# Block preparation in two steps and a block sooner, LayerNorm in halves, and a split V Wo product in a hybrid decoder layer

**Profiler page.** The page is one execution under the profiler, slowest core; times in us unless marked ns, Lnnn a source line. Parts: engine busy times, 40 slices in busy tenths (PEclk is TensorE's granted clock), DMA queues, the critical chain, the costliest instruction groups (busy, mean ns, idle before and its releaser), DMA issues.

```text
span 937.6 us, 13151 instructions; the slowest of 8 cores (927.4 to 937.6 us)
## 1 busy us (share of the span) xinstructions
PE 864.8 (92%) x4859; PEld 437.9 (47%) x4936; DVE 390.1 (42%) x498; ACT 307.8 (33%) x551; POOL 132.9 (14%) x289
## 2 busy tenths in 40 slices
PE   2899998799899789889999999999999999999996
PEld 1756443346484344444444444444444444444443
DVE  2477646427615657767642212332123321222213
ACT  2332344432633467676343101232012330111111
POOL 3211114102103122232121000000010000100000
PEclk9999999899999899999999999999999999999999
DMA  9696046475857147576789002310013101120011
GB/s 194 151 193 141 1 138 199 113 195 93 163 82 210 28 66 196 139 177 161 179 207 208 14 6 84 112 46 23 24 66 113 48 20 45 45 91 0 1 45 67
DMA packets 25311, 95.85 MB, mean 102 GB/s; under 512 B 2944, under 2 KB 3072, under 8 KB 24480
## 3 DMA queue, kind: packets, MB, share of 16 engines
q0 software_dynamic: 7776, 33.03, 21.7%
q1 hardware_dynamic: 17472, 61.97, 19.6%
HBM read 107.05 MB, written 20.97 MB: 137 GB/s over the span
## 4 chain that ended last, share of the span: by engine, by line
PE 74%; DVE 9%; ACT 6%; issue 4%; DMA 3%; POOL 3%; DVEq 0%; SPq 0%; POOLq 0%; ACTq 0%
PE pp L372 72%; ACT t L352 6%; DVE t L365 4%; DMA t<-x 3%; PE pp L431 2%; DVE t L355 2%; POOL t L355 1%; DVE t L972 1%; DVE t L359 1%; POOL t L359 1%; DVE t L603 1%; DVE t L369 0%; POOL t L375 0%; DVEq L187 0%; SPq L375 0%
## 5 line engine op out<-in xcount | busy, mean ns | idle before, releaser
L372 PE MATMUL pp<-t,t 128*128 128x512 bf16 (+3 forms) x4195 | 828.4, 356 | 13.2 <-DVE t L365 3.4
L372 PEld LDWEIGHTS pp<-t,t 128*128 128x128 bf16 (+1 forms) x4272 | 398.3, 99 | 418.9 <-issue 23.4
L352 ACT ACTIVATE t<-pp 128x512 f32<-128x512 f32 (+6 forms) x233 | 179.5, 777 | 525.9 <-PE pp L372 480.3
L355 DVE TENSOR_TENSOR t<-pp,t 128x512 bf16<-128x512 f32 (+2 forms) x124 | 91.6, 743 | 222.3 <-PE pp L372 196.0
L365 DVE SCALAR_TENSOR_TENSOR t<-pp,t,t 128x1024 f32<-128x1024 f32 (+1 forms) x49 | 61.8, 1261 | 152.4 <-POOL t L355 152.1
L359 POOL TENSOR_SCALAR t<-t 128x1 f32<-128x1 f32 (+2 forms) x100 | 30.1, 301 | 655.9 <-ACT t L352 644.9
L431 PE MATMUL pp<-t,t 128*128 128x128 bf16 (+1 forms) x664 | 51.6, 222 | 52.1 <-DVE t L365 30.5
L365 DVE SCALAR_TENSOR_TENSOR t<-t,t,t 128x1024 bf16<-128x1024 f32 (+2 forms) x51 | 65.3, 1283 | 72.4 <-POOL t L355 57.4
L431 PEld LDWEIGHTS pp<-t,t 128*128 128x128 bf16 (+1 forms) x664 | 42.3, 99 | 72.7 <-issue 63.6
L355 DVE TENSOR_TENSOR t<-t,t 128x1024 f32<-128x1024 f32 (+3 forms) x58 | 72.7, 1257 | 5.9 <-DVE t L365 5.5
L355 POOL TENSOR_TENSOR t<-t,t 128x1 f32<-128x1 f32 (+2 forms) x101 | 60.6, 600 | 15.3 <-ACT t L352 0.4
(11 more groups left out here) (26 smaller groups left out, 66.2 us busy)
## 6 DMA issues: line engine op xcount, KB each, us to landing
t<-x SPq DMA_DIRECT2D x68, 512.0 KB, 6.1
x<-t SPq DMA_DIRECT2D x24, 512.0 KB, 4.1
t<-w_gu POOLq DMA_DIRECT2D x22, 512.0 KB, 6.2
out<-t SPq DMA_DIRECT2D x15, 512.0 KB, 2.8
t<-w_dn POOLq DMA_DIRECT2D x6, 768.0 KB, 15.5
t<-gains SPq DMA_DIRECT2D x6, 512.0 KB, 10.5
t<-w_ing POOLq DMA_DIRECT2D x8, 256.0 KB, 17.0
t<-w_inc POOLq DMA_DIRECT2D x4, 512.0 KB, 10.9
```

What stands on the lines that cost most here:

```text
L352: S.op("act", lambda e: e.activation(out=out, in_=in_, func=func, **kw), reads, writes)
L355: S.op(eng, lambda e: e.tensor_tensor(out=out, in0=in0, in1=in1, op=op), reads, writes)
L372: S.op("pe", lambda e: e.matmul(out, lhsT=lhsT, rhs=rhs, start=start, stop=stop), reads, writes, signal)
```

**Starting point.**

| | before |
|---|---|
| time, median of 3 runs | 938.98 us (938.87 to 943.34) |
| the profiled execution's own time | 939.12 us |
| its span on the slowest core (core 6) | 937.6 us |
| spans of the cores | 927.4 to 937.6 us |
| TensorE matmul busy | 864.8 us (92%) |
| VectorE busy | 390.1 us (42%) |
| ScalarE busy | 307.8 us (33%) |
| GpSimd busy | 132.9 us (14%) |

**Computes.**

```python
def parallel_conv_mixer(h, ...):
    u = jnp.einsum("bsd,dc->bsc", h, w_mix_in)                 # 1024 -> 2560 columns
    b_a, c_a, v_a, glu_v, glu_g = jnp.split(u, ...)            # 5 x 512
    y_a = b_a * causal_dwconv(c_a * v_a, conv_a_w)             # 3 taps
    z = causal_dwconv(glu_v * jax.nn.sigmoid(glu_g), conv_b_w) + conv_b_b   # 31 taps
    y_b = jax.nn.silu(layernorm(z, ln_b_g, ln_b_b))
    return jnp.einsum("bsc,cd->bsd", jnp.concatenate([y_a, y_b], -1), w_mix_out)

def memory_cross_attention(h, mem_n, w_q, w_k, w_v, w_o):      # 4 heads of 256
    q, k, v = ...
    p = jax.nn.softmax(jnp.einsum("bshd,bmhd->bhsm", q, k) * (256 ** -0.5), axis=-1)
    return jnp.einsum("bse,ed->bsd", jnp.einsum("bhsm,bmhd->bshd", p, v).reshape(...), w_o)

x = x + rmsnorm(parallel_conv_mixer(rmsnorm(x, mix_pre_g), ...), mix_post_g)
x = x + rmsnorm(memory_cross_attention(rmsnorm(x, xa_pre_g), rmsnorm(mem, mem_norm_g), ...), xa_post_g)
x = x + rmsnorm(swiglu_ffn(rmsnorm(x, ffn_pre_g), ...), ffn_post_g)   # hidden 2816
```

**Modification.**

- The first output stage loads the next half's blocks 0 to 3 at other steps, takes their squares at steps 3, 5 and 7 and scales them a step later; the loads of blocks 4 to 7 stand before the last stores of the stage instead of inside the GLU loop.
- LayerNorm's inverse root, bias and normalization run on rows 0 to 3 and 4 to 7 separately. The memory blocks' transposes (`fill_t`) move ahead of the last channel product, and their buffer `hmT` lies elsewhere.
- The halo products move behind the last GLU block; two GLU parts swap their halves, and the copies in `z_t` swap engines.
- In the second output stage, three blocks of attention input are prepared instead of two, and the first two are transposed there; the exponential's table is loaded at its last step.
- Of eight V Wo products, five stay ahead of the attention loop and three go into its step 1. In the loop preparation and transposes run a block further ahead, and the feed-forward input's blocks 2 and 3 are prepared a step sooner.

```diff
-        hmT = gbuf([128, 8, NMEM], BF16, Z0 + 16640, ["hmT0", "hmT1"], "hmT")
+        hmT = gbuf([128, 8, NMEM], BF16, C0 + 16384, ["hmT0", "hmT1"], "hmT")
...
-                copy_on("act" if q % 2 else "dve", zp[:, q * 8:(q + 1) * 8, HT:HT + TAU],
+                copy_on("dve" if q % 2 else "act", zp[:, q * 8:(q + 1) * 8, HT:HT + TAU],
...
-        def ln_norm():
-            for r in range(P):
-                act(zc[:, r, :], zc[:, r, :], AF.Identity, zck + ["lns"], ["zr%d" % r],
+        def ln_norm(r0, r1):
+            for r in range(r0, r1):
+                act(zc[:, r, :], zc[:, r, :], AF.Identity, zck + ["lr%d" % r0], ["zr%d" % r],
                     scale=lns[:, 64 + r:65 + r], bias=lns[:, 72 + r:73 + r])
...
             cv_unit(t, 0, (lambda h: build_wc(4 + h)) if t == 0 else None)
+            if t == 0:
+                halo_zp()
             z_t(t)
...
             cv_unit(t, 2, lambda h: ln_stats(0, 4) if h == 0 else None)
+            ln_rstd(0, 4)
             b_unit(0)
+            ln_bias(0, 4)
             ln_stats(4, 8)
-            ln_rstd()
+            ln_norm(0, 4)
+            ln_rstd(4, 8)
             b_unit(1)
-            ln_bias()
+            ln_bias(4, 8)
             conv_a(2)
-            cv_unit(t, 3)
-            ln_norm()
+            fill_t()
+            cv_unit(t, 3, lambda h: ln_norm(4, 8) if h == 0 else None)
             b_unit(2)
             n_t(0, 2)
             conv_a(3)
             b_unit(3)
             n_t(2, 4)
-            fill_t()
...
-        glu_part([(3, 0), (3, 1), (0, 2), (1, 2)])
+        glu_part([(0, 2), (1, 2), (3, 0), (3, 1)])
...
-        halo_z()()
-        halo_expand()
         build_wc(0)
...
         build_wc(2)
+        halo_z()()
+        halo_expand()
         build_wc(3)
-        halo_zp()
...
-        def pn(b):
-            hp[b] = px2(px1(xn[b]), xn[b])
+        def pn1(b):
+            pt1[b] = px1(xn[b])
+
+        def pn2(b):
+            hp[b] = px2(pt1[b], xn[b])

         def ex0(b):
-            if b in (1, 3, 5, 7):
-                xn[b // 2] = load_x(x_d[8 + b // 2])
+            if b in (0, 2, 5, 6):
+                i = {0: 0, 2: 1, 5: 2, 6: 3}[b]
+                xn[i] = load_x(x_d[8 + i])
             if b in (3, 5, 7):
-                pn(b // 2 - 1)
-            if b in (5, 6):
-                t_x(b - 5, hp[b - 5], "act")
+                pn1((b - 3) // 2)
+            if b in (4, 6):
+                pn2((b - 4) // 2)
+            if b in (6, 7):
+                t_x(b - 6, hp[b - 6], "act")

         out_stage(0, ex0)
+        for b in range(4, 8):
+            xn[b] = load_x(x_d[8 + b])
         flush()
+        pn2(2)
         for b in range(8):
-            if b + 4 < 8:
-                xn[b + 4] = load_x(x_d[8 + b + 4])
             if b + 3 < 8:
...
-            if b in (4, 6):
-                i = b // 2 - 2
+            if b in (2, 4, 6):
+                i = b // 2 - 1
                 xa[i] = xres[i]
                 pre_a(i)
-                sca_a(i)
+            if b in (3, 5, 7):
+                sca_a(b // 2 - 1)
+            if b in (6, 7):
+                t_a(b - 6)
+            if b == 7:
+                act(epsc[:, 0:1], epsc[:, 1:2], AF.Exp, ["epsc"], ["epsd"])
...
-        t_a(0)
-        b_mm(0, 8)
+        b_mm(0, 5)
...
-            if i + 1 < NB:
-                t_a(i + 1)
             if i >= 3:
                 po[i - 3][1]()
             if i < NB:
                 sc_mm(i)
                 sc_max(i)
-            if i + 2 < NB:
-                pre_a(i + 2)
+            if i + 3 < NB:
+                pre_a(i + 3)
             if i < NB:
                 sc_exp(i)
+            if i == 1:
+                b_mm(5, 8)
             if 1 <= i <= NB:
                 t_p(i - 1)
+            if i + 2 < NB:
+                t_a(i + 2)
             if i >= 3:
                 po[i - 3][2]()
-            if i + 2 < NB:
-                sca_a(i + 2)
+            if i + 3 < NB:
+                sca_a(i + 3)
...
-            if i in (4, 6, 8, 9):
-                k = {4: 0, 6: 1, 8: 2, 9: 3}[i]
+            if i in (4, 6, 7, 8):
+                k = {4: 0, 6: 1, 7: 2, 8: 3}[i]
                 x3[k] = xa[k]
                 h3p[k] = prep3(k)
```

More of the change, by code:

```diff
@@ L606, in ln_stats, with ln_rstd, ln_bias @@
                      ["lns"], ["lns"])
-        def ln_rstd():
+        def ln_rstd(r0, r1):
             mv = lns[:, 48:64].rearrange("p (r k) -> p r k", k=2)
-            ts("pool", lns[:, 64:72], mv[:, :, 1], LN_EPS, None, ADD, None, ["lns"], ["lns"])
-            tt("pool", lns[:, 64:72], lns[:, 64:72], epsc[:, 1:2].broadcast_to([128, 8]), POW, ["lns", "epsc"], ["lns"])
-        def ln_bias():
-            mv = lns[:, 48:64].rearrange("p (r k) -> p r k", k=2)
-            stt(lns[:, 72:80], mv[:, :, 0], -1.0, lns[:, 64:72], MUL, MUL, ["lns"], ["lns"])
-        def ln_norm():
-            for r in range(P):
-                act(zc[:, r, :], zc[:, r, :], AF.Identity, zck + ["lns"], ["zr%d" % r],
+            k = "lr%d" % r0
+            ts("pool", lns[:, 64 + r0:64 + r1], mv[:, r0:r1, 1], LN_EPS, None, ADD, None, ["lns"], [k])
+            tt("pool", lns[:, 64 + r0:64 + r1], lns[:, 64 + r0:64 + r1], epsc[:, 1:2].broadcast_to([128, r1 - r0]), POW,
+               [k, "epsc"], [k])
+        def ln_bias(r0, r1):
+            mv = lns[:, 48:64].rearrange("p (r k) -> p r k", k=2)
+            k = "lr%d" % r0
+            stt(lns[:, 72 + r0:72 + r1], mv[:, r0:r1, 0], -1.0, lns[:, 64 + r0:64 + r1], MUL, MUL, ["lns", k], [k])
+        def ln_norm(r0, r1):
+            for r in range(r0, r1):
+                act(zc[:, r, :], zc[:, r, :], AF.Identity, zck + ["lr%d" % r0], ["zr%d" % r],
                     scale=lns[:, 64 + r:65 + r], bias=lns[:, 72 + r:73 + r])
@@ L925, in ex1, with t_a @@
                 gload()
-            if b in (4, 6):
-                i = b // 2 - 2
+            if b in (2, 4, 6):
+                i = b // 2 - 1
                 xa[i] = xres[i]
                 pre_a(i)
-                sca_a(i)
+            if b in (3, 5, 7):
[4 more added lines that the diff above has]
+                act(epsc[:, 0:1], epsc[:, 1:2], AF.Exp, ["epsc"], ["epsd"])
+        def t_a(i):
+            s = i % 2
+            t8(hst[hq[i]], "hs%d" % hq[i], h2T[:, s, :, :], ["h2T%d" % s], "act")
         tset[0] = [0]
@@ L936, in build_program @@
         dma("sp", "G2", G2[:], gain_d[GN_FFPRE], [], ["G2"])
-        def t_a(i):
-            s = i % 2
-            t8(hst[hq[i]], "hs%d" % hq[i], h2T[:, s, :, :], ["h2T%d" % s], "act")
         def b_mm(r0, r1):
@@ L1018, in build_program @@
             flush()
-            if 8 <= i + 4 < NB:
-                load_a(i + 4)
+            if 8 <= i + 5 < NB:
+                load_a(i + 5)
             if 1 <= i <= NB:
@@ L1031, in build_program @@
                 sc_max(i)
-            if i + 2 < NB:
-                pre_a(i + 2)
+            if i + 3 < NB:
+                pre_a(i + 3)
             if i < NB:
                 sc_exp(i)
+            if i == 1:
+                b_mm(5, 8)
             if 1 <= i <= NB:
                 t_p(i - 1)
+            if i + 2 < NB:
+                t_a(i + 2)
             if i >= 3:
                 po[i - 3][2]()
-            if i + 2 < NB:
-                sca_a(i + 2)
+            if i + 3 < NB:
+                sca_a(i + 3)
             if 2 <= i < NB + 2:
                 po[i - 2] = attn_out(i - 2, xa[i - 2])
-            if i in (4, 6, 8, 9):
-                k = {4: 0, 6: 1, 8: 2, 9: 3}[i]
+            if i in (4, 6, 7, 8):
+                k = {4: 0, 6: 1, 7: 2, 8: 3}[i]
                 x3[k] = xa[k]
                 h3p[k] = prep3(k)
-            if i in (5, 7, 9, 10):
-                k = {5: 0, 7: 1, 9: 2, 10: 3}[i]
+            if i in (5, 7, 8, 9):
+                k = {5: 0, 7: 1, 8: 2, 9: 3}[i]
                 t_3(k, h3p[k], "act")
```

**Forecast.** TensorE, busy 92% of the span, was taken to bound the kernel through waits for block preparation and the clock behind them. 8.5 + 2.5 + 6 + 5 + 2 = 24 us, 20 kept, gave 919 us, range 912 to 928.

**Outcome.** Run time went down by 1.4%.

The kernel takes 927.94 us (median; 927.61 to 928.54) against 938.92 us before (938.54 to 943.34): 0.986 of it, 95% interval 0.9837 to 0.9883. The forecast was 919 us, range 912 to 928. Executions in which one die was disturbed are left out throughout. Since the time is that of the slowest of eight cores, the median core of an execution is given beside it: 923.3 to 924.3 us after, 932.7 to 937.6 before.

What follows compares the result with a forecast made beforehand.

Steps and rivals of the forecast that it cites:

- The first output stage: End of that stage: three transposes wait 10.6 us in all; 8.5 us come off, 2 stay, and the clock gives 2.5.
- the late load of block 4: First output stage: the load leaves SyncE's in-order queue only at 165.95, behind the stores, causing the longest wait, 6.19 us.
- Mixing stages: Seven ScalarE waits, 3.9 us, go almost whole; with the memory blocks' other wait, halo steps and clock, 6 us gained.
- Attention: the step that failed: Attention: of 14.9 us of waits on VectorE scalings 5 us come off; exponential-normalize chain and feed-forward preparation keep theirs.
- The clock: It falls behind each idle stretch; its return gives 2.5 us at the first output stage, 2 at the start of attention.
- The counted-on loss: Of 24 us only 20 kept: freed transposes partly meet the next wait, delayed V Wo products waiting for an exponential.
- the feared one: Added ScalarE and VectorE work stalls TensorE at each second-output-stage block, split V Wo products wait: about 945 us; slower 0.04.

**Why the prediction was only partly right.**

**The main cause.** The change made the kernel 11.0 us faster (938.92 to 927.94 us) because it removes idle time of TensorE ahead of attention: the third score product starts 19.05 us sooner. It did not gain more because the new order inside the attention loop lengthened the loop from 122.2 to 131.0 us. Four times the softmax normalization queued on VectorE behind the scaling of a feed-forward block that still waited for its inverse root, and TensorE waited 10.9 us for it instead of 6.1, with the clock falling behind (0.95 of full speed granted over the loop instead of 0.99). Moving that scaling alone behind the normalization brought the loop to 124.7 us. The forecast range of 912 to 928 us holds the result only at its edge: two of four executions took 928.2 and 928.5 us. About half of the forecast gain came, 11 of 20 us.

**The first output stage: mechanism right, sizes too large.** The forecast took 8.5 us of waits off and gave 2.5 us for the clock, with the late load of block 4 as the cause of the longest wait. From the beginning of this stage to the last input transposes of the next half the kernel gained 6.9 us. The waits of the stage went from a core median of 9.7 to 3.4 us; the one left, 3.4 us for block 2's scaling behind the last post-norm, was forecast at 2. That leaves about 0.6 us for the clock: behind the wait that is left, 16 products take 5.30 us on the slowest core, where they take 3.62 at full clock. The place of the load explains less than was argued: with only the loads put back behind the stores the long wait came back on three cores of eight. With only the one-step preparation put back it stayed away. Each part covers for the other.

**Mixing stages: mechanism right, size too small.** 6 us were forecast for LayerNorm halves, memory-block transposes and halo together. 9.8 us came, if the 2.0 ahead of the first convolution, where the halo products moved, are counted in: 3.2 in the first mixing stage and 4.6 in the second. The ScalarE waits of the transposes fell from 3.9 to 0.8 us. The parts of the change in these stages were not undone one at a time.

**Attention: the step that failed.** The forecast took 5 us of waits off: the query transposes, a block earlier, cover the first ones, and the normalization and the feed-forward preparation keep theirs. The first ones did go, 2.49, 1.05 and 1.78 us ahead of the third score product. But the later ones were not kept: 1.46, 1.72, 1.38 and 1.50 us became 3.30, 3.66, 1.30 and 2.66, and that for the last normalization grew from 2.2 to 3.2. What was overlooked is what the moved query transposes bring along: their copy out of PSUM, 1.0 us on ScalarE, now runs between the exponentials and the square of the feed-forward block, so root, scaling and normalization all shift. With the square put ahead of that copy the waits fell to 2.4, 3.0, 0.2 and 1.8 us, by 3.5 of the 4.8 us that they had grown, and the time to 925.4 us. With the feed-forward blocks prepared at the steps of before, but in the new order, they came to 11.9 us and the time to 931.4 us: the neighbouring steps were not the cause. With the whole loop order put back the waits on scalings in the loop were 9.4 us instead of 15.0 and the time 923.5 us, 0.979 of the kernel before instead of 0.986.

**The clock.** It came back where it was forecast, 0.83 to 0.94 at the end of the first output stage and 0.87 to 0.93 at the start of attention, and was lost anew in the loop: 0.91 of full speed from 340 to 395 us, a mixture of its two levels, 1.2 and 2.4 GHz. Sixteen products behind a wait of 3.30 us took 4.94 us instead of 3.62, at a granted clock of 0.72. The Trainium skill, "TensorE: Matmul & The Clock Gate", section "What's actually happening", calls the throttled state the default that activity releases; the trace agrees in kind, with 4.94 against 3.62 us. The forecast has the clock fall behind each idle stretch; that is too much, for behind the four loop waits of 1.38 to 1.72 us in the kernel before the products kept 3.4 to 3.6 us.

**The counted-on loss, the feared one, and luck.** The forecast kept 20 of its 24 us because delayed V Wo products must wait for an exponential. They do: TensorE waits 2.8 and 0.7 us there. The feared stalls at each block of the second output stage did not come; the longest wait around its end is 3.0 us. All 24 us were to come ahead of the third score product, since the rest of the loop was to stay as it was; 20 kept against 19.05 measured there looks exact, but is in part luck. The mixing stages gave 3.8 us more than their 6, the first output stage 4.1 less than its 11, and the stretch with the second output stage and the start of attention only 1.2 of the 7 us that the waits and the clock there were to give, where 4 us had been set aside for new waits. What missed altogether was the loop, at 8.9 us longer instead of unchanged.

**What stays open.** The moved scaling left new waits of 6.2 us, for a transposing bank whose copy stands late on VectorE; whether a better place for both exists was not tried. Of the 4.8 us by which the four waits grew, 1.3 have no cause shown, nor has the longer wait for the last normalization.

**What to carry to other kernels.**

When an operation is moved, follow everything that it triggers on the other engines: moving transposes moves their copy, and here 1.0 us of copy in front of a square was worth 3.5 us of waits, of the 4.8 us by which four waits grew (6.1 to 10.9 us). On an engine that runs in program order, an operation whose operand is late holds up ready ones behind it; look for idle time of that engine ahead of short work which the bottleneck needs, and put the late operation behind it. The Trainium skill, "Perfetto Trace Analysis", section "Optimization Strategy", advises to make blocking dependencies "start sooner, or complete faster"; the runs here agree (scaling moved: loop 131.0 to 124.7 us) and add that the next wait then has to be read, since 6.2 us of new ones appeared.

**What was unexpected of the hardware.**

What a wait costs in clock does not follow from its length alone. In the kernel after, the same wait of 2.66 us at the same place of the loop left the 16 products behind it at 3.62 us on two cores and made them 4.9 to 5.3 us on six. In the kernel before, a wait of 1.78 us left them at 3.62 us on some cores and made them 5.30 on two. The load of the exponential's table took 1.28 us on ScalarE (294.22 us), and the next activation started at 295.51, right behind it.
